# Prompt attention by pairs of heads, with packed scores and the forget sums added on VectorE

**Trace summary.** One profiled execution on the slowest core, in us unless ns is written; L12 is line 12 of the kernel. 1 busy time (PEld: TensorE's weight loads), 2 busy tenths in 40 slices (PEclk: granted clock), 3 DMA queues, 4 the chain that ended last, 5 costly groups with the idle time before them and its releaser, 6 DMA issues. The chain is left out here.

```text
span 4393.3 us, 64529 instructions
## 1 busy us (share of the span) xinstructions
PE 3858.2 (88%) x23932; PEld 3576.1 (81%) x23932; DVE 2228.7 (51%) x4008; ACT 940.1 (21%) x1746; POOL 1229.2 (28%) x930
## 2 busy tenths in 40 slices
PE   8997688857989889999999799867886889999997
PEld 8997477746753489999999699766785879999996
DVE  3254688433220226655556566327764166565654
ACT  2000333125332211111111222113442021111112
POOL 4221233222000123323332133214443243333331
PEclk9999788767689899999999899887886989999998
DMA  5244211022026211111110122222214121111111
GB/s 176 82 154 165 64 54 26 5 85 72 1 86 205 77 38 53 50 36 53 33 53 24 32 94 92 84 72 64 73 37 106 38 58 34 54 37 53 33 43 49
DMA packets 365848, 290.63 MB, mean 66 GB/s; under 512 B 100831, under 2 KB 326175, under 8 KB 365333
## 3 DMA queue, kind: packets, MB, share of 16 engines
q1 hardware_dynamic: 317624, 231.15, 18.1%
q10 hardware_dynamic: 48060, 57.33, 3.8%
HBM read 216.39 MB, written 73.99 MB: 66 GB/s over the span
## 5 line engine op out<-in xcount | busy, mean ns | idle before, releaser
L982 PE MATMUL fup_acc<-ffn_high,fup_wh 128*128 128x364 f32 (+1 forms) x2112 | 699.8, 331 | 46.8 <-POOL fup_wl L906 42.5
L983 PE MATMUL fup_acc<-ffn_low,fup_wh 128*128 128x364 f32 (+1 forms) x2112 | 698.5, 331 | 0.0
L984 PE MATMUL fup_acc<-ffn_high,fup_wl 128*128 128x364 f32 (+1 forms) x2112 | 696.1, 330 | 0.0
L982 PEld LDWEIGHTS fup_acc<-ffn_high,fup_wh 128*128 128x128 f32 x2112 | 400.4, 190 | 48.9 <-POOL fup_wl L906 41.3
L1163 DVE TENSOR_TENSOR trunk_xT<-fup_dn,trunk_xT 128x364 f32<-128x364 f32 x528 | 282.7, 535 | 255.1 <-PE fup_dn L1014 255.1
L983 PEld LDWEIGHTS fup_acc<-ffn_low,fup_wh 128*128 128x128 f32 x2112 | 400.8, 190 | 0.0
L984 PEld LDWEIGHTS fup_acc<-ffn_high,fup_wl 128*128 128x128 f32 x2112 | 400.5, 190 | 0.0
L1012 PE MATMUL fup_dn<-fup_gh,fup_dh 128*128 128x364 f32 (+1 forms) x1056 | 346.9, 328 | 0.0
L1013 PE MATMUL fup_dn<-fup_gl,fup_dh 128*128 128x364 f32 (+1 forms) x1056 | 345.9, 328 | 0.0
L1014 PE MATMUL fup_dn<-fup_gh,fup_dl 128*128 128x364 f32 (+1 forms) x1056 | 345.4, 327 | 0.0
L335 PE MATMUL p_acc<-p_wh,even_in_high 128*128 128x296 f32 (+1 forms) x936 | 281.4, 301 | 10.5 <-DVE even_in_low L374 7.9
(11 more groups left out here) (718 smaller groups left out, 8459.2 us busy)
## 6 DMA issues: line engine op xcount, KB each, us to landing
fup_ws<-in_ffn_w_up SPq DMA_DIRECT2D x88, 512.0 KB, 3.9
fup_ds<-in_ffn_w_down SPq DMA_DIRECT2D x22, 1024.0 KB, 5.9
fs_kp<-in_cache_fox_k SPq DMA_DIRECT2D x64, 256.0 KB, 2.9
fs_vp<-in_cache_fox_v SPq DMA_DIRECT2D x64, 256.0 KB
ev<-p_o ACTq DMA_DIRECT2D x104, 148.0 KB, 1.8
p_ws<-in_ev_w_in SPq DMA_DIRECT2D x12, 1184.0 KB, 6.9
qkv<-gqkv_conv ACTq DMA_DIRECT2D x24, 544.0 KB, 2.7
gqkv_ws<-in_od_w_in SPq DMA_DIRECT2D x24, 512.0 KB, 4.1
```

Source lines behind the costliest of these rows:

```text
L982: pe.matmul(ps, wh[:, b, k], xh[:, k, c0:c0 + w_], start=(k == 0), stop=False)
L983: pe.matmul(ps, wh[:, b, k], xl[:, k, c0:c0 + w_], start=False, stop=False)
L984: mm = pe.matmul(ps, wl[:, b, k], xh[:, k, c0:c0 + w_], start=False, stop=(k == KD - 1))
```

**Old kernel.**

- median of 3 runs: 4412.67 us (4377.76 to 4418.99)
- span of the profiled execution: 4393.3 us
- TensorE matmul busy, whole span: 3858.2 us (88%)
- VectorE, ScalarE, GpSimd busy: 2228.7, 940.1, 1229.2 us
- preparation stage, 969 to 1027 us: 58 us, granted clock 0.71
- prompt stage, 1027 to 1273 us: 246 us, granted clock 0.74

**Computes.**

```python
def fox_attend_prompt(q, k, v, logf):
    scale = Dh ** -0.5
    Fk = jnp.cumsum(logf, axis=1).transpose(0, 2, 1)
...
        s = jnp.einsum('bqhd,bkhd->bhqk', qi, k, preferred_element_type=F32) * scale
        s = s + Fq[..., :, None] - Fk[..., None, :]
        qpos = blk * Q_BLOCK + jnp.arange(Q_BLOCK)
        s = jnp.where(kpos[None, :] <= qpos[:, None], s, -jnp.inf)
        p = jax.nn.softmax(s, axis=-1)
        return jnp.einsum('bhqk,bkhd->bqhd', p.astype(v.dtype), v)
...
    q = rmsnorm(q.reshape(B, T, H_A, DH_A), W['fox_q_gain'][e])
    k = rmsnorm(k.reshape(B, T, H_A, DH_A), W['fox_k_gain'][e])
    o_a = o.reshape(B, T, FOX_W) * jax.nn.sigmoid(og)
```

**Modification.** Units are now a pair of heads and a block of query rows, 32 in all. Queries and keys of two heads lie under each other, one head on partitions 0 to 63 and the other on 64 to 127; a preparation block has 8 transposes instead of 16. The queries are negated, so a score in PSUM is minus the product. The forget sums are stored in DRAM, and each pair's sums are loaded broadcast to all partitions; GpSimd adds the mask for the diagonal blocks. VectorE adds them to the scores with `tensor_tensor_reduce`, which writes the biased scores to SBUF and takes the minimum; the exponential works in place with scale -1. The transposed weights are copied in groups of up to four blocks, some by VectorE. The values are the stationary operand (64 columns) and the weights stream, so the output comes transposed, one head in each half of the partitions. The gate is divided by the row sum on GpSimd, transposed on TensorE, and multiplied into the output on VectorE, which writes the result straight to its place; the transposes of outputs are gone. In the preparation the key gains move from VectorE to GpSimd.

```diff
+                if i == 2:
+                    sp.wait_ge(F_done, 1)
+                    sp.dma_start(rowF, FT[:]).then_inc(F_out, 16)
...
+            def root(i):
                 r = rows_of(i)
                 pool.wait_ge(meaned, i + 1)
                 pool.tensor_tensor(rstd[:r, i, :], ms[:r, i, :], C["half"][:r, :2 * H], ALU.pow).then_inc(rooted, 1)
+            def gain_keys(i):
+                r = rows_of(i)
+                pool.wait_ge(scaled, i + 1)
+                if i >= 2:
+                    pool.wait_ge(outs[i % 2], 16 * (i // 2))
+                pool.tensor_tensor(ko[:r, i % 2], qa[:r, i % QB, H:, :], bc(gains[:r], 1, H), ALU.mult)\
+                    .then_inc(ko_done, 1)
+            root(0)
+            root(1)
+            pool.wait_ge(gains_in, 16)
+            for i in range(N):
+                if i + AHEAD < N:
+                    root(i + AHEAD)
+                gain_keys(i)
...
-                for n in range(2 * H):
-                    if i < NT:
-                        mm = pe.transpose(ps[i % 2][:A, n // 4, n % 4, :], qa[:, i % 2, n, :], C["ident"][:])
-                    else:
-                        h, k = n % H, n // H
-                        mm = pe.transpose(ps[i % 2][:DH, 2 * k + h % 2, h // 2, :NS], qs[:NS, n, :],
-                                          C["ident"][:NS, :NS])
+                if i >= QB:
+                    pe.wait_ge(stored, i - QB + 1)
+                for n in range(8):
+                    mm = pe.transpose(ps[i % QB][:, n, :r], qa[:r, i % QB, 2 * n:2 * n + 2, :].rearrange("p h d -> p (h d)"),
+                                      C["ident"][:r, :r])
                 mm.then_inc(turned, 1)
+                if i == 0:
+                    sum_forgets()
...
+            def scale_rows(i):
+                r = rows_of(i)
+                dve.wait_ge(rooted, i + 1)
+                if i >= QB:
+                    dve.wait_ge(turned, i - QB + 1)
+                    dve.wait_ge(ko_done, i - QB + 1)
+                dve.tensor_tensor(qa[:r, i % QB], pf[:r, i % RING, :].rearrange("p (h d) -> p h d", d=DH),
+                                  bc(rstd[:r, i, :], 2, DH), ALU.mult).then_inc(scaled, 1)
...
+                if i == 1:
+                    dve.wait_ge(summed, 1)
+                    dve.tensor_copy(FT[:], psF[:NT * H, 0:P]).then_inc(F_done, 1)
...
-def fox_prompt(nc, C, v, v_in, qkA, sog, mixT, page_table, table, table_in, pool_lf, lp, l_in):
+def fox_prompt(nc, C, v, v_in, QK, sog, mixT, rowF, page_table, table, table_in, pool_lf, lp, l_in):
+    PAIRS = H // 2
+    U = PAIRS * NT
...
+        mask = ph.sb("mask", [P, P])
+        FB, FD = (ph.sb(n, [P, 2, 2, SEQ]) for n in ("FB", "FD"))
+        pr = ph.sb("pr", [P, 2, 2, SEQ])
+        pT = ph.sb("pT", [P, 2, 2, NT, P])
+        gT = ph.sb("gT", [P, 2, P])
+        lo, lo1, rs, ri = (ph.sb(n, [P, U, 2]) for n in ("lo", "lo1", "rs", "ri"))
+        S = [ph.ps(f"S{b}", [P, 2 * 512]) for b in range(2)]
+        psT = [ph.ps(f"psT{b}", [P, 4, P]) for b in range(2)]
+        psO, psG = ph.ps("psO", [P, 512]), ph.ps("psG", [P, 512])
...
+        groups = []
+        for u in range(U):
+            for hb in range(2):
+                for g0 in range(0, u % NT + 1, 4):
+                    groups.append((u, hb, g0, min(g0 + 4, u % NT + 1)))
+        def by_dve(n):
+            return groups[n][1] == 1 and groups[n][2] == 0
...
+            for m in range(2):
+                sp.dma_start(FB[:, m].rearrange("p h t -> p (h t)"),
+                             rowF[2 * m * NT:(2 * m + 2) * NT].rearrange("a t -> (a t)").partition_broadcast(P))\
+                    .then_inc(fb_in[m % 2], 16)
...
+            for m in range(2, PAIRS):
+                sp.wait_ge(biased, 2 * NT * (m - 1))
+                sp.wait_ge(fd_set, 4 * (m - 1))
+                sp.dma_start(FB[:, m % 2].rearrange("p h t -> p (h t)"),
+                             rowF[2 * m * NT:(2 * m + 2) * NT].rearrange("a t -> (a t)").partition_broadcast(P))\
+                    .then_inc(fb_in[m % 2], 16)
...
+            def diagonal(m, j):
+                pool.wait_ge(fb_in[m % 2], 16 * (m // 2 + 1))
+                if m >= 2:
+                    pool.wait_ge(biased, 2 * NT * (m - 1))
+                part = slice(j % 2 * 512, (j % 2 + 1) * 512)
+                src, dst = (t[:, m % 2, j // 2, part].rearrange("p (n t) -> p n t", t=P) for t in (FB, FD))
+                pool.tensor_tensor(dst, src, bc(mask[:], 1, 4), ALU.add).then_inc(fd_set, 1)
+            for j in range(4):
+                diagonal(0, j)
+            for u in range(U):
+                m, qt = unit(u)
+                if qt < 4 and m + 1 < PAIRS:
+                    diagonal(m + 1, qt)
+                pool.wait_ge(rinv, u + 1)
+                rows = sog[:, qt, m * P:(m + 1) * P].rearrange("p (h d) -> p h d", d=DH)
+                pool.tensor_tensor(rows, rows, bc(ri[:, u, :], 2, DH), ALU.mult).then_inc(gated, 1)
...
-            def score(i, u):
-                hb, qt = divmod(u, NT)
-                h = i * 2 + hb
-                pe.wait_ge(expd, i * U + (u + 1))
+            def score(u):
+                m, qt = unit(u)
+                if u:
+                    pe.wait_ge(biased, 2 * u)
                 L = (qt + 1) * P
                 for c0 in range(0, L, 512):
                     w = min(512, L - c0)
-                    mm = pe.matmul(S[u % 2][:, c0 // 512, :w], qkA[:A, h, qt * P:(qt + 1) * P],
-                                   qkA[:A, H + h, c0:c0 + w], start=True, stop=c0 + w < L)
-                pe.matmul(S[u % 2][:, (L - 1) // 512, (L - P) % 512:(L - P) % 512 + P], unit[:], mask[:], start=False,
-                          stop=True).then_inc(scored, 1)
-            def value(i, u):
-                hb, qt = divmod(u, NT)
-                pe.wait_ge(copied, i * U + (u + 2))
-                pe.wait_ge(gated, i * U + (u + 1))
+                    for hb in range(2):
+                        rows = slice(hb * DH, (hb + 1) * DH)
+                        mm = pe.matmul(S[hb][:, c0:c0 + w], QK[rows, 0, m, qt * P:(qt + 1) * P],
+                                       QK[rows, 1, m, c0:c0 + w], start=True, stop=True)
+                        if c0 + w == L:
+                            mm.then_inc(scored, 1)
+            def turn(u):
+                for n in of_unit(u):
+                    _, hb, g0, g1 = groups[n]
+                    pe.wait_ge(expd, 2 * u + hb + 1)
+                    if n >= 2:
+                        wait_copied(pe, n - 1)
+                    for kt in range(g0, g1):
+                        mm = pe.transpose(psT[n % 2][:, kt - g0, :], pr[:, u % 2, hb, kt * P:(kt + 1) * P], C["ident"][:])
+                    mm.then_inc(turned, 1)
+            def value(u):
+                m, qt = unit(u)
+                wait_copied(pe, of_unit(u)[-1] + 1)
+                if u:
+                    pe.wait_ge(mixed, u)
                 for kt in range(qt + 1):
-                    mm = pe.matmul(psO[:, 0:DH], pT[:, u % 2, kt, :], v[:, kt, (i * 2 + hb) * DH:(i * 2 + hb + 1) * DH], start=(kt == 0),
-                                   stop=(kt == qt))
+                    for hb in range(2):
+                        rows = slice(hb * DH, (hb + 1) * DH)
+                        mm = pe.matmul(psO[rows, :P], v[:, kt, (2 * m + hb) * DH:(2 * m + hb + 1) * DH],
+                                       pT[:, u % 2, hb, kt, :], start=(kt == 0), stop=(kt == qt))
                 mm.then_inc(valued, 1)
-            def body(i):
-                score(i, 0)
-                for u in range(U):
-                    qt = u % NT
-                    if u + 1 < U:
-                        score(i, u + 1)
-                    pe.wait_ge(expd, i * U + (u + 3))
-                    pe.wait_ge(copied, i * U + (u + 1))
-                    for kt in range(qt + 1):
-                        mm = pe.transpose(psT[:, kt, :], pr[:, u % 2, kt * P:(kt + 1) * P], C["ident"][:])
-                    mm.then_inc(turned, 1)
-                    if u:
-                        value(i, u - 1)
-                value(i, U - 1)
-                pe.wait_ge(gated, i * U + (U + 1))
-                for half in range(2):
-                    pe.wait_ge(mixed, i * 2 + (half + 1))
-                    for t in range(4):
-                        mm = pe.transpose(psM[:, t, :], o[:, half * 4 + t].rearrange("p h d -> p (h d)"),
-                                          C["ident"][:])
-                    mm.then_inc(o_turned, 1)
-            for i in range(turns):
-                body(i)
+            def turn_gate(u):
+                m, qt = unit(u)
+                pe.wait_ge(gated, u + 1)
+                if u:
+                    pe.wait_ge(g_copied, u)
+                pe.transpose(psG[:, :P], sog[:, qt, m * P:(m + 1) * P], C["ident"][:]).then_inc(g_turned, 1)
+            score(0)
+            for u in range(U):
+                if u + 1 < U:
+                    score(u + 1)
```

(176 more changed lines are left out.)

80 lines of the change are left out of this document (29 added, 51 removed).

**Outcome.** New time over old: 0.9867, so faster.

The changed kernel takes 4340.29 us (median of 4 runs, 4334.99 to 4363.4) against 4413.07 us for the kernel before: a ratio of 0.9867, with a 95% interval of 0.9818 to 0.9917. The two profiled executions span 4333.3 and 4393.3 us. The 60 us between them lie in four stretches: the prompt stage is 62 us shorter (1026.4 to 1273.7 us before, 1038.0 to 1223.3 us after), the preparation 6.7 us longer (57.1 against 63.8 us), all work ahead of it 5 us longer, and all work behind the stage about 10 us shorter. The change touches neither of the last two. The medians lie 73 us apart and not 60, since the profiled execution of the kernel before was 18 us shorter than its median run and that of the changed kernel 5 us.

The account below looks back on a forecast made before the run. TensorE was taken to bound the prompt attention: 131 us of work, 22 us of handoffs and 9 us of later start make 162 us instead of 246; with 3 us from preparation, 87 us less, 4325 us, range 4280 to 4370.

Parts of the forecast that it names:

- the clock: Prompt stage: TensorE's mean granted clock stays near the 0.74 of the kernel before.
- the size of what packing saves: Prompt attention on TensorE: side-by-side products cut scores from 63 to 32 us and values from 60 to 30 us.
- a wait that it left out: Forget sums: spreading the first ones from memory, with four mask additions, delays the stage's start by 9 us; no later wait.
- the preparation: Preparation before the prompt stage: gains 3 us with half the transposes.
- the values': Value products on TensorE, 128 streamed columns in two column halves: 30 us at full clock instead of 60.
- the scores': Score products on TensorE, two of 64 rows side by side: 32 us at full clock instead of 63.
- 97 us of work at full clock: TensorE in the prompt stage, with 32 turned gates: about 97 us at full clock, 131 us at 0.74.
- the diagonal ones: VectorE's 64 diagonal passes of addition and minimum: 287 + 83 ns for 128 columns.
- its work: VectorE in the prompt stage: about 67 us of adding and minimum, 100 us with copies, gates and reciprocals, not above TensorE.
- The first addition: Start of the prompt stage: 9 us later, for spreading the first forget sums and four mask additions.
- the 22 us allowed: Units waiting on each other in the loop of score, minimum, exponential, turn and copy: 0.7 us for each of 32.
- The way to slower: Prompt loop doesn't overlap at all: some 290 us for the stage, 4457 us in all; chance 0.02 of slower by over 1%.

**Why the prediction was right, and which of its steps failed.**

The direction and the size of the whole were right: 4325 us forecast, 4340 measured, inside the range of 4280 to 4370. The path to it was not. Four of its steps failed: the clock, the size of what packing saves, a wait that it left out, and the preparation. They cancelled in part.

**The clock was the failed step, and its rise is the largest part of the gain.** The prediction kept TensorE's granted clock at the 0.74 of the kernel before. After the change it was 0.83 over the prompt stage with its pause, and 0.97 over the last 100 us. The stage's time can be split into three parts: TensorE's work at full clock (the stage in a hundred equal windows, the busy time of each times its own granted clock, added up), the time that the lower clock adds to it, and TensorE's rest. The kernel before has 170 us of work, 61 us by the clock and 16 us of rest, together 247. The changed kernel has 121, 8 and 56 us, together 185. So the clock gives back 53 us, and the shorter work 49 us, while rest costs 39 us more. The gain by the clock doesn't hang on the packed products: with the forget sums' load moved ahead and nothing packed, TensorE had 163 us of work, only 7 less than before the change (the mask products and the output transposes are gone), and yet the stage took 185.8 us instead of 247.3, since the lower clock added 5 us instead of 61.

That the clock in the kernel before was a cost which an edit can remove is shown directly. When only its value products streamed 128 columns instead of 64, which adds work and no result, the program went from 4421.0 to 4345.0 us (ratio 0.9831), the stage in the profiled executions from 247 to 201 us and the mean clock from 0.74 to 0.97. The lower clock cost 6 us of that stage instead of 61. The seven runs with narrow products spread over 45 us, the four with wide ones over 7. A busy engine at half clock looks like a busy engine; the busy share of the kernel before, 230.3 of 246 us, hid this, and I read the mean clock as a condition of the stage and not as something that the work in it brings about.

In the kernel before the clock fell at 1082 us, in the end of the first pair, where only transposes and narrow products were left. The Trainium skill, page "TensorE: Matmul & The Clock Gate", section "PE-mode transpose", says that transposes do not count as busy for the clock the way products do. The traces agree in part only: the same operations at the third pair's end left the clock at 1.00, and so did the inner pairs' ends in the run with wide value products. From 1110 to 1152 us TensorE was busy 42 of 42 us at 0.50. The table of clock states on that page of the Trainium skill, section "What's actually happening", ties the full clock to TensorE being busy; the trace differs, and the measurement decides.

**Packing worked and saved 41 us of TensorE's work, not the 61 us taken for it.** The mechanism was right: scores of two heads in 1.99 us where one head took 1.94 and the unpacked pair 3.60, and 16 value products in 1.97 us instead of 3.33 in turn. The Trainium skill, page "TensorEngine Tiling (Array Packing)", section "Key Properties", says that different tiles run loads and products in parallel; the trace agrees. With nothing packed and all else equal the program took 4339.0 instead of 4305.8 us, and the stage 185.8 instead of 153.3. Of the work saved some 20 us are the values' (30 forecast) and some 21 the scores' (31 forecast). What is left was sized too small as well: the prediction had 97 us of work at full clock, and the kernel has 121. A packed value product costs 0.12 instead of 0.10 us, a transpose 0.13 instead of 0.11, a turned gate 0.26 instead of 0.11. The work was too small and the clock too low, and the two errors met: 131 us forecast, 129.6 us busy. That agreement is luck.

**A wait of 36 us was not seen.** The prediction treated the loads of forget sums as a cost of the start only. The load for the third pair stood in SyncE's program behind 64 page loads of 1.1 us, from 1045.9 to 1116.8 us, and TensorE paused from 1087.2 to 1123.3. It could have been read before: the 64 page loads took 71.3 us in the kernel before, and nothing waited for them. With the load moved after the 32nd page load the stage took 153.3 instead of 185.3 us, and the program 4305.8 us, a ratio of 0.9785 instead of 0.9867.

**The preparation became 6.7 us longer; a gain of 3 us was forecast.** Half the transposes were gone, but TensorE was idle most of that time (busy 22 of 57 us before). GpSimd got the key gains beside its inverse square roots, 1.26 and 3.84 us in turn, and a block took 5.07 us; with the gains back on VectorE the preparation took 55.0 instead of 63.8 us (one run). VectorE's scaling also took 2.27 instead of 1.22 us where it met GpSimd's product. The Trainium skill, page "SBUF — State Buffer", section "SBUF: two separate sides", says that VectorE with two inputs from SBUF and a GpSimd instruction that reads SBUF exclude each other on a shared port pair for the whole of an instruction; the 1.05 us more beside a product of 1.26 us agree.

**The rest held, or missed by little.** VectorE's wide passes cost what such passes did in the kernel before, the diagonal ones 347 instead of 287 ns, and its work (82 us, 100 forecast) stayed below TensorE's. The first addition began 9.6 us after the stage (9 forecast). Units handed over with less loss than the 22 us allowed: with the early load TensorE rested 24.6 us in all, the start and a wait of 4.5 us for the fourth pair's sums among them. The way to slower, a loop that does not overlap (its terms add to 294 us, not 290), did not occur.

The sum for the stage, from 247 us: less 49 us of work, 41 of them by packing, less 53 us by the clock, plus 39 us of rest, 36 of them for the late load: 185 up to rounding, as measured. Without that load's wait it would have been 153 us, against the 162 forecast.

What stays open: why the clock stays high in the new order. With the values multiplied the old way round in it, 64 streamed columns each, the clock stayed at 0.95 (4337.1 us, stage 168.6 us), where the kernel before, with the same value products, had 0.74. The new order differs in packed scores, in having no mask products, and in what surrounds a pair's end. With the old ends of pairs put back as well the clock fell for about 6 and 3 us only (0.92 over a stage of 181.2 us); in both runs the attention output is not the reference's, as the gate meets an output that is not transposed. In the kernel before, wide products at the ends alone brought 0.9% of the 1.7% that wide products everywhere did: the fall at the first pair's end was gone, and the 31 us at half clock at the start stayed. So, as far as one profiled execution of each shows, both the end of a pair and the width of the streams elsewhere take part in the kernel before; which of the other differences counts in the new one was not tried.

**What to carry to other kernels.**

Read the granted clock in windows of tens of microseconds beside the busy share, and look first at a stretch that is fully busy at half clock. Here streaming more columns for the same loads was faster than streaming fewer (4345.0 against 4421.0 us), with more work; try it and measure, since the cause behind it stays open. Before a load is made part of the critical path, look at what stands ahead of it in its issuing engine's program, at 1.1 us an issue here, and put it where its buffer comes free. Work moved to an engine that "has time" should be added to the cycle of that engine for one block, not to its busy share.

**What the runs showed of the hardware that I had not expected.**

- TensorE stayed at 0.50 of its clock for about 84 us, for 73 of them busy without a break, and came back by itself. With wide value products the stretch at half clock at the start of the stage took 14 us instead of 31.
- The end of a pair, with the same operations and waits, went with a fall of the clock at the first and last pair, and left it at 1.00 at the third.
- Two products of 64 rows, or of 64 stationary columns, that alternate take much less than their times in turn: 1.99 us for two heads' scores against 3.60 us (and 1.94 us for one head before the change), and 1.97 us for 16 value products against 3.33 us.
- A scaling on VectorE went from 1.22 to 2.27 us where it began within 0.1 us of a GpSimd product of 1.26 us.
